# Attention tokens in runs of sixteen, rotary on GpSimd, five stage slots and two sets of scan outputs

### What does this kernel compute?

```
xm   = RMSNorm(x) * (1 + scale1) + shift1
u, q, k, v, gate_s, gate_a = xm @ w_in           # 1024 | 1024 | 256 | 256 | 2048 | 2048
S    = GLU(gelu(bidirectional scan of u))        # 64 groups of 16 channels, 64 complex states
A    = softmax(rotary(q) @ rotary(k).T, window of 128 keys each side, cached keys, a sink per head) @ v
x   += gate1 * ((sigmoid(gate_s) * (S @ w_ssm_o) + sigmoid(gate_a) * (A @ w_attn_o)) @ w_out)
x   += gate2 * ConvFFN(RMSNorm(x) * (1 + scale2) + shift2)
```

### What does the change do?

Five parts. `NSG` goes from 3 to 5. `Ah` and `Bh` go from three sets to two, and a set's writer waits for y of two rounds before; the slots take the memory that the sets give up. `hfin` moves to a place that attention does not overwrite, and SyncE waits for its store at the end of attention's loads and not before the hand-over. The order of tokens in an attention tile becomes (i, j) with j running fastest over 16: a tile is eight runs of sixteen neighbouring columns; queries, keys, values, mask and the copy to `osrc` follow. The rotary of heads 1 to 7 moves from VectorE to GpSimd, as three instructions of the same shapes for each head, behind the issue of the z loads, which itself waits for the rotary of head 0.

```
-    NSG = 3
+    NSG = 5
...
-    Ah = [tile("Ah%d" % i, GC * NJ, BF16) for i in range(3)]
-    Bh = [tile("Bh%d" % i, GC * NJ, BF16) for i in range(3)]
+    Ah = [tile("Ah%d" % i, GC * NJ, BF16) for i in range(2)]
+    Bh = [tile("Bh%d" % i, GC * NJ, BF16) for i in range(2)]
...
-        if r >= 3:
-            e.wait_ge(*at("ss_pe", ("y", rounds[r - 3][0], 2)))
+        if r >= 2:
+            e.wait_ge(*at("ss_pe", ("y", rounds[r - 2][0], 2)))
...
+    def by_tile(t):
+        return t.rearrange("p (q i j) -> p i q j", i=8, j=16)
+    def of_tokens(t):
+        return t.rearrange("p i (q j) -> p i q j", j=16)
...
# act_fills
-                to = vT3[:, m - 10, :].rearrange("p (j i) -> p i j", i=8)[:, t0 // NJ:(t0 + n_) // NJ, :]
-                e.activation(out=to, in_=ij(ps[:, :n_]), func=ACT.Identity).then_inc(*done("ev_act", ("vT", m, ti)))
+                to = by_tile(vT3[:, m - 10, :])[:, t0 // NJ:(t0 + n_) // NJ, :, :]
+                e.activation(out=to, in_=of_tokens(ij(ps[:, :n_])), func=ACT.Identity).then_inc(*done("ev_act", ("vT", m, ti)))
...
# sp_mix, sp_att
-        e.wait_ge(*at("out_h", "all"))
...
             if i >= 2:
-                e.wait_ge(*at("rope", (heads[i - 2], "sum")))
+                e.wait_ge(*at(rope_of(heads[i - 2]), (heads[i - 2], "sum")))
...
+        e.wait_ge(*at("out_h", "all"))
...
# pool_att
+        e.wait_ge(*at("rope", (0, "sum")))
         for k in range(8):
             e.dma_start(out=zsrc[:, k, :], in_=z_T[k * 128:(k + 1) * 128, :]).then_inc(*done("ld_z", "all", by=16))
...
+    def rope_of(h):
+        return "rope_p" if 1 <= h < 8 else "rope"
+
+    def pool_rope(e):
+        for h in range(1, 8):
+            i = heads.index(h)
+            P, Q = Pq[i % 2], Qq[i % 2]
+            e.wait_ge(*at("scaled", "s"))
+            e.wait_ge(*at("ld_p%d" % (i % 2), h))
+            e.tensor_tensor(out=P, in0=P, in1=ropeC, op=ALU.mult).then_inc(*done("rope_p", (h, "c")))
+            e.wait_ge(*at("ld_q%d" % (i % 2), h))
+            e.tensor_tensor(out=Q, in0=Q, in1=ropeS, op=ALU.mult).then_inc(*done("rope_p", (h, "s")))
+            e.wait_ge(*at("rope_p", (h, "s")))
+            e.tensor_tensor(out=by_tile(qT3[:, h, :]), in0=of_tokens(ij(P)), in1=of_tokens(ij(Q)), op=ALU.add).then_inc(
+                *done("rope_p", (h, "sum")))
...
# dve_rope_sum
-            e.tensor_tensor(out=to, in0=P3, in1=Q3, op=ALU.add).then_inc(*done("rope", (h, "sum")))
+            e.tensor_tensor(out=by_tile(qT3[:, h, :]), in0=of_tokens(P3), in1=of_tokens(Q3), op=ALU.add).then_inc(*done("rope", (h, "sum")))
...
# dve_oT
-        to = ij(osrc[:, h, :])[:, :, qt * 16:(qt + 1) * 16].rearrange("p i j -> p j i")
-        e.tensor_copy(out=to, in_=out_oT(t).rearrange("p (j i) -> p j i", i=8)).then_inc(*done("at_dve", ("oT", t)))
+        to = ij(osrc[:, h, :])[:, :, qt * 16:(qt + 1) * 16]
+        e.tensor_copy(out=to, in_=out_oT(t).rearrange("p (i j) -> p i j", i=8)).then_inc(*done("at_dve", ("oT", t)))
...
# dve_att
-                if h < 7 and qt == 3:
-                    dve_rope_cos(e, h + 1)
-                if h < 7 and qt == 5:
-                    dve_rope_sin(e, h + 1)
-                if h < 7 and qt == 7:
-                    dve_rope_sum(e, h + 1)
...
# pool
         pool_att(e)
+        pool_rope(e)
         pool_weights(e, n_mix + NS, len(worder))
```

More of the change, by code:

```diff
@@ L295, in emit @@
     dvec = const("dvec", "dvec_f")
-    hfin = tile("hfin_t", 2 * 64 * 5)
     PBst = tile("PBst", GC * 128, BF16)
@@ L318, in emit @@
     um = [tile("um%d" % i, NTOK, BF16) for i in range(2)]
+    hfin_at = cur[0]
+    hfin = tile("hfin_t", 2 * 64 * 5)
     vT3 = vT.rearrange("p (h t) -> p h t", h=2)
@@ L345, in emit @@
     v3 = v_tm.rearrange("p (t c) -> p t c", c=256)
+    assert cur[0] <= hfin_at
     END = 229344
@@ L980, in dve_scan @@
         e.wait_ge(*at("ss_dve", ("T", r)))
-        if r >= 3:
-            e.wait_ge(*at("ss_pe", ("y", rounds[r - 3][0], 2)))
-        e.tensor_tensor(out=Ah[r % 3], in0=Wd, in1=cosT, op=ALU.mult).then_inc(*done("ss_dve", ("Ah", r)))
-        e.tensor_tensor(out=Bh[r % 3], in0=Wd, in1=sinT, op=ALU.mult).then_inc(*done("ss_dve", ("Bh", r)))
+        if r >= 2:
+            e.wait_ge(*at("ss_pe", ("y", rounds[r - 2][0], 2)))
+        e.tensor_tensor(out=Ah[r % 2], in0=Wd, in1=cosT, op=ALU.mult).then_inc(*done("ss_dve", ("Ah", r)))
+        e.tensor_tensor(out=Bh[r % 2], in0=Wd, in1=sinT, op=ALU.mult).then_inc(*done("ss_dve", ("Bh", r)))
     def pe_sel(e, r):
@@ L1020, in pe_y @@
                 e.matmul(o, lhsT=v3g(Mm[rr % 3])[:, gl, :], rhs=u, start=False, stop=False)
-                e.matmul(o, lhsT=v3g(PCst[rr % 4])[:, gl, :], rhs=vj(Ah[rr % 3])[:, gl, :], start=False, stop=False)
-                mm = e.matmul(o, lhsT=v3g(PCsw[rr % 4])[:, gl, :], rhs=vj(Bh[rr % 3])[:, gl, :], start=False, stop=(rr == r + 1))
+                e.matmul(o, lhsT=v3g(PCst[rr % 4])[:, gl, :], rhs=vj(Ah[rr % 2])[:, gl, :], start=False, stop=False)
+                mm = e.matmul(o, lhsT=v3g(PCsw[rr % 4])[:, gl, :], rhs=vj(Bh[rr % 2])[:, gl, :], start=False, stop=(rr == r + 1))
         mm.then_inc(*done("ss_pe", ("y", gc, t)))
@@ L1226, in dve_rope_sum @@
         if h < 8:
-            to = qT3[:, h, :].rearrange("p (j i) -> p i j", i=8)
-            e.tensor_tensor(out=to, in0=P3, in1=Q3, op=ALU.add).then_inc(*done("rope", (h, "sum")))
-        else:
[L1230 to L1233, removed]
+            e.tensor_tensor(out=by_tile(qT3[:, h, :]), in0=of_tokens(P3), in1=of_tokens(Q3), op=ALU.add).then_inc(*done("rope", (h, "sum")))
+        else:
+            toA, toB = by_tile(kT3[:, h - 8, 128:1152]), by_tile(kT3[:, h - 8, 1280:1536])
+            e.tensor_tensor(out=toA, in0=of_tokens(P3[:, :, 0:128]), in1=of_tokens(Q3[:, :, 0:128]), op=ALU.add).then_inc(*done("rope", (h, "sumA")))
+            e.tensor_tensor(out=toB, in0=of_tokens(P3[:, :, 128:NJ]), in1=of_tokens(Q3[:, :, 128:NJ]), op=ALU.add).then_inc(*done("rope", (h, "sum")))
     def pe_values(e):
@@ L1285, in pe_scores @@
         if qt == 0:
-            e.wait_ge(*at("rope", (h, "sum")))
+            e.wait_ge(*at(rope_of(h), (h, "sum")))
         if t >= 2:
@@ L1404, in dve_att @@
             if n < NT_:
-                h, qt = tiles[n]
                 dve_max(e, n)
-                if h < 7 and qt == 3:
-                    dve_rope_cos(e, h + 1)
-                if h < 7 and qt == 5:
-                    dve_rope_sin(e, h + 1)
-                if h < 7 and qt == 7:
-                    dve_rope_sum(e, h + 1)
             if 0 <= n - 3 < NT_:
@@ L1962 @@
     tok = np.array([8 * j + i for i in range(8) for j in range(NJ)])
+    nat = np.array([8 * (p % 16) + p // 16 for p in range(128)])
     qi = np.arange(128)[:, None]
@@ L2016 @@
             edge[:, 1, e0 // 8 - 1] = 0
+        mask = np.ascontiguousarray(mask[nat].reshape(128, 8, 5, 128)[:, :, :, nat].reshape(128, 8, 640))
         m.update(bm=bm, mask=mask, edge=edge, ropeC=np.ascontiguousarray(rC[:, tok]), ropeS=np.ascontiguousarray(rS[:, tok]), ckT=ck, cv=cv)
```

### Where does the old version spend its time?

The page is one execution under the profiler, slowest core; times in us unless marked ns, Lnnn a source line. Parts: engine busy times, 40 slices in busy tenths (PEclk is TensorE's granted clock), DMA queues, the critical chain, the costliest instruction groups (busy, mean ns, idle before and its releaser), DMA issues.

```text
span 2734.2 us, 39444 instructions; the slowest of 8 cores (2710.8 to 2734.2 us)
## 1 busy us (share of the span) xinstructions
PE 2223.4 (81%) x14354; PEld 1264.3 (46%) x14474; DVE 1525.5 (56%) x2337; ACT 705.7 (26%) x1183; POOL 95.9 (4%) x185
## 2 busy tenths in 40 slices
PE   0218988889989145479999699999999999999994
PEld 0114554555555133345555255555555555555552
DVE  3763687868877377755544745555555555111115
ACT  1214234434344144440011422222222222000000
POOL 0000000000000100000000000000000000000000
PEclk9758999989999567779999899999999999999997
DMA  9994687767877921037885233333333333633334
GB/s 166 222 226 96 136 172 176 180 149 174 181 166 163 212 59 39 20 100 203 215 232 167 60 62 62 62 62 62 62 62 62 62 62 74 167 62 57 63 64 164
DMA packets 112925, 327.17 MB, mean 120 GB/s; under 512 B 20960, under 2 KB 73568, under 8 KB 94944
## 3 DMA queue, kind: packets, MB, share of 16 engines
q0 software_dynamic: 26064, 169.95, 35.2%
q1 hardware_dynamic: 86672, 154.68, 18.0%
HBM read 427.54 MB, written 66.98 MB: 181 GB/s over the span
## 4 chain that ended last, share of the span: by engine, by line
PE 67%; DVE 15%; DMA 8%; issue 5%; ACT 2%; SPq 1%; another core or an unknown queue 1%; DVEq 1%; ACTq 0%
PE psum L1636 27%; PE psum L1719 14%; PE psum L710 8%; PE psum L1433 6%; DMA sg_T<-stage 4%; PE psum L1454 3%; PE psum L1458 3%; PE psum L766 2%; DVE qT L1228 2%; DVE osrc L1353 1%; DMA Qq<-qk_T 1%; DMA mmask_f<-mmask 1%; DMA kTo<-stage 1%; DVE x L1774 1%; PE psum L1318 1%
## 5 line engine op out<-in xcount | busy, mean ns | idle before, releaser
L1636 PE MATMUL psum<-xm,wbuf 128*128 128x512 bf16 (+1 forms) x4047 | 742.1, 343 | 9.1 <-DVE accA L1675 4.7
L1636 PEld LDWEIGHTS psum<-xm,wbuf 128*128 128x128 bf16 x4128 | 404.4, 98 | 347.0 <-issue 8.1
L710 PE MATMUL psum<-xm,wbuf 128*128 128x480 bf16 (+1 forms) x2112 | 423.2, 359 | 17.1 <-ACT stage L733 15.6
L1719 PE MATMUL psum<-act,wd 128*128 128x480 bf16 (+1 forms) x2112 | 380.9, 344 | 0.0
L710 PEld LDWEIGHTS psum<-xm,wbuf 128*128 128x128 bf16 x2112 | 210.2, 101 | 202.8 <-issue 48.7
L1719 PEld LDWEIGHTS psum<-act,wd 128*128 128x128 bf16 x2112 | 206.7, 98 | 174.0
L1524 DVE SCALAR_TENSOR_TENSOR x<-psum,modv,x 128x384 f32<-128x384 f32 (+1 forms) x192 | 75.5, 435 | 348.2 <-PE psum L1719 265.8
L733 ACT ACTIVATE stage<-psum 128x480 f32<-128x480 f32 x132 | 71.4, 541 | 280.6 <-PE psum L710 159.2
L1651 ACT ACTIVATE accB<-psum,convb_f,convw_f 128x1280 f32<-128x1280 f32 x44 | 62.3, 1417 | 310.6 <-PE psum L1636 310.6
L1433 PE MATMUL psum<-msrc,wbuf 128*128 128x480 bf16 (+1 forms) x768 | 138.6, 344 | 2.0 <-DVE msrc L1554 2.0
L1651 ACT ACTIVATE accA<-psum,convb_f,convw_f 128x1280 f32<-128x1280 f32 x44 | 62.4, 1417 | 265.9 <-PE psum L1636 263.9
(11 more groups left out here) (257 smaller groups left out, 2985.8 us busy)
## 6 DMA issues: line engine op xcount, KB each, us to landing
wbuf<-wmod POOLq DMA_DIRECT2D x48, 1024.0 KB, 13.3
wbuf<-wupa POOLq DMA_DIRECT2D x22, 1024.0 KB, 8.2
wbuf<-wupb POOLq DMA_DIRECT2D x22, 1024.0 KB, 8.1
wd<-wdown POOLq DMA_DIRECT2D x32, 704.0 KB, 6.3
sg_T<-stage SPq DMA_DIRECT2D x64, 240.0 KB, 5.0
aux<-sg_T SPq DMA_DIRECT2D x64, 240.0 KB, 3.8
x_t<-xT SPq DMA_DIRECT2D x4, 2560.0 KB, 68.5
x<-xT SPq DMA_DIRECT2D x16, 640.0 KB, 30.6
```

The lines of the kernel that those rows point to most:

```text
L710: mm = e.matmul(ps[:, :n_], lhsT=wv[:, k, mi * 128:(mi + 1) * 128], rhs=xm3[:, k, t0:t0 + n_], start=(k == 0), stop=(k == 15))
L1636: mm = e.matmul(psum[:, base + t0:base + t0 + n], lhsT=wv[w][:, k, mi * 128:(mi + 1) * 128], rhs=xm2v[:, k, t0:t0 + n], start=(k == 0), st ...
L1719: mm = e.matmul(banks[ti][:, :n], lhsT=wv[:, k, :], rhs=act3[:, half * 22 + k, t0:t0 + n], start=(half == 0 and k == 0), stop=(half == 1 a ...
```

### How fast was the old version?

| | before |
|---|---|
| runs, median | 2734.85 us |
| the profiled execution | 2735.81 us |
| its span, core 4 | 2734.2 us |
| spans of the other cores | 2710.8 to 2730.4 us |
| TensorE / VectorE / ScalarE / GpSimd busy | 81% / 56% / 26% / 4% |
| granted clock of TensorE, core 4 | 0.915 of 2.4 GHz |
| DMA, mean over the span | 120 GB/s |

### What happened to the run time?

Run time went down by 6.1%.

The changed kernel takes 2575.43 us in the median, against 2734.85 before: 0.939 of the time, 95% interval 0.9315 to 0.9464. The profiled execution took 2575.64 us, 160.2 less than the profiled one of before; its slowest core is core 7 with a span of 2574.1. I forecast 2616, a gain of 119. The direction was right and the range held the time, but two terms of the sum were too small.

A forecast was written before the change was run, and what follows sets the result against it. No engine was taken as full: a ring of waits on late stores bound the scan, a chain of loads attention's start, VectorE's rotary and scattered writes the tile loop. 32 + 14 + 73 = 119 us off gave 2616 us, range 2566 to 2660.

The forecast's parts named there:

- Slots: Projections with the scan: five stage slots instead of three gain 32 us, bounds 0 to 60.
- The ring: First stretch: ScalarE waits for stores of stage slots, TensorE for ScalarE, VectorE for TensorE's selection matmul (92.5 us).
- TensorE's waits ... are what I take as gained: Slots step: TensorE's waits on ScalarE at lines 913 and 710, 31.9 us, counted as the gain.
- The start: Start of attention: earlier key loads, shorter sums, faster head 0 loads, with 0.5 for final states: 14 us, 8 to 18.
- the delayed z: Start of attention: without z beside them, key loads land 3 us sooner and head 0's loads take 2.2 less.
- The loop: Attention's tile loop: rotary off VectorE and cheaper copies take heads from 30.9 to 21.0 us; 73 us, bounds 56 to 94.
- Two tiles after the sinks I take as bound by TensorE at its lower clock: nothing: Tile loop: two tiles a head after the sink tiles gain nothing from the 0.35 us shorter copy.
- the clock stays up: Rival, tile loop: TensorE stays at 2.4 GHz, 36 us less, 21 counted; 2595 us; chance 0.13.
- Stores did land late: Rival, slots: DMA engines, not the number of slots, set the stores' landing, losing 32 us; 2648 us; chance 0.17.
- Runs are cheaper to write: Opposite rival: runs of sixteen no cheaper than single elements, losing 17 us of copies, 8 of start; 2641 us; chance 0.11.
- shared path: Rival, tile loop: VectorE stands still while GpSimd works, 63 us over seven heads; 2679 us; chance 0.06.
- GpSimd did not become the bound: Opposite rival, tile loop: GpSimd is the bound from 7.0 us an instruction; at 14 us, 2763 us; chance 0.04.

The follow-up runs named there:

- e2: The changed kernel with three stage slots in place of five, memory otherwise laid out alike, two sets of scan outputs kept; 2625 to 2628 us.
- e3: The changed kernel with attention's old token order, so sums and copies write single elements again, rotary still on GpSimd; 2624 to 2627 us.
- e6: The changed kernel with the eight z loads issued at once, not behind head 0's rotary; 2592 to 2595 us.
- e4: The changed kernel with rotary of heads 1 to 7 back on VectorE, behind maxima of tiles 3, 5 and 7, new order kept; 2620 to 2624 us.
- e5a: The changed kernel with four unused VectorE reductions in a row behind the maximum of tile 7 of heads 0 to 6; 2631 to 2638 us.

### Why was the prediction right in direction and short in size?

1. **Slots: 32 forecast, 46.9 measured, the step mis-sized.** The ring was as described: stores, ScalarE, TensorE, VectorE. Of the 31.9 us of waits that I summed, 25.1 went, and TensorE's idle time fell by 29.9. What failed is the step "TensorE's waits ... are what I take as gained": as the whole gain it leaves out that in these runs a TensorE which waits less is granted a higher clock. 0.93 to 0.97 is worth 17.1 us here. That the median of the cores gains 31, next to my 32, is luck: its waits are shorter than those of the core that I read (19.3 us less idle time), and the clock, which I had at nothing, makes up for it (10.6).
2. **Two sets and values in runs: nothing forecast.** e2 bears out the sets. ScalarE's copies of values became shorter by 1.2 to 1.8 us each, beside other work; no run undid them alone, nor the later wait for the final states (0.5 forecast).
3. **The start: 14 forecast, 12.7 measured on the slowest core,** 17 between the medians of the cores. The sums, 8.2 forecast, are worth 10.7 by e3; the delayed z, 3 + 2.2 = 5.2, is 8.6 by e6, where the keys' part was 5.6 rather than 3. The forecast of the one was short by a quarter, of the other by two fifths; together the two runs give 19.3 for a gain of 17, so they share a part or the runs differ by it, which was not separated. That core 4 of before and core 7 of after stand so close is chance, their stretches being one of the shortest and one of the longest of their kernels.
4. **The loop: 73 forecast, 97.8 measured, above its upper bound.** Two steps failed. "Two tiles after the sinks I take as bound by TensorE at its lower clock: nothing" did not hold even at the lower clock: in e4 and e5a they take 1.60 and 1.5 to 1.9 us where head 7 of before has 1.74 and 2.27. And the copy was taken at 0.35, measured 0.21; at the lower clock the sink tiles lost 0.8 and 0.5 us (3.97 and 3.72 to 3.20 and 3.24) and not 0.35 each. These make some 2 us a head, by estimate 15 of the 25 missing. The rest is the rival "the clock stays up", to which I gave 0.13: it came true for most heads, at some 10 us in the loop. I had priced it at 21, from the share of time instead of from the tiles that TensorE holds.
5. **GpSimd: 3 us an instruction taken, 2.9 measured.** It is never waited for. The Trainium skill (GPSIMD Engine Reference, Engine selection) puts elementwise work of two inputs at about twice VectorE's time; the trace agrees, 2.9 against 1.48 us. That rule spoke against the move and did not decide it: VectorE's time is on the path of every tile and GpSimd's is not.
6. **The other rivals.** Stores did land late, and it did no harm. Runs are cheaper to write. VectorE's maxima took 0.82 us beside GpSimd's rotary and 0.82 behind it (240 and 272 of them on eight cores), so no shared path shows. The lock that the Trainium skill (SBUF — State Buffer, Who interferes with whom) has is for VectorE instructions with two SBUF inputs or in a two-port mode; of those with two SBUF inputs no run here tells, as none stands in the loop beside GpSimd. GpSimd did not become the bound.

What remains open is why cores differ so much with three slots, how the 30 us of e3's loop divide, and how much of the 4.6 us ahead of the first selection is the change's.

### What carries over to other kernels?

Where an engine that feeds TensorE has long waits taken out of its order, count the clock as a term of its own: TensorE's busy time in the stretch at the old and the new level, or the duration of the same tile at both. Look for writes of single 2-byte elements whatever the engine, since making them runs was worth about as much in the loop as moving rotary to another engine (57 and 65 us). And where a ring with few slots makes cores differ, price the slot by the slowest core, not by the mean, and expect that value to move from run to run (37 and 47 us here).

### What was not expected of the hardware?

- The price of single-element writes is much the same on three engines: VectorE 5.82 and 1.49 us for a sum of 1280 elements, single and in runs of sixteen; GpSimd 5.94 and 2.89; ScalarE 2.32 and 0.57 for a copy of 480. So GpSimd, half as fast in runs, equals VectorE where the writes are scattered.
- The instruction behind such a write looks dearer than it is. The sink column, one element a partition and the same code in both orders, has records of 0.44 us behind a scattered copy and of 0.15 behind one in runs. But records overlap, and either ends 0.07 us behind its copy. So the difference lies inside the copy's own time. In the kernel before (core 4) and after (core 7):

```profile
1172.63 0.70 DVE L1353 COPY osrc<-psum 128x128 bf16<-128x128 bf16 x1
1172.96 0.44 DVE L1333 COPY psum<-sink_f 128x1 f32<-128x1 f32 x1
...
1020.97 0.21 DVE L1378 COPY osrc<-psum 128x128 bf16<-128x128 bf16 x1
1021.10 0.15 DVE L1358 COPY psum<-sink_f 128x1 f32<-128x1 f32 x1
```

- One stall of 1.4 us a head left the clock of the loop at 0.90; three or four of them brought it to 0.79 and one of 5.6 us a head to 0.73, with the same matmuls around them. Such a reduction is not the only way: e3 has none, and its clock is 0.81.
